# One of eight channel chunks of a 31-tap convolution, moved from TensorE to VectorE in six of eight passes

**Profiler page.** One profiled execution on the slowest core, in us unless ns is written; L12 is line 12 of the kernel. 1 busy time (PEld: TensorE's weight loads), 2 busy tenths in 40 slices (PEclk: granted clock), 3 DMA queues, 4 the chain that ended last, 5 costly groups with the idle time before them and its releaser, 6 DMA issues.

```text
span 4331.6 us, 72957 instructions; the slowest of 8 cores (4301.6 to 4331.6 us)
## 1 busy us (share of the span) xinstructions
PE 4194.7 (97%) x25420; PEld 1952.2 (45%) x25420; DVE 2076.8 (48%) x3275; ACT 1584.4 (37%) x2586; POOL 203.7 (5%) x549
## 2 busy tenths in 40 slices
PE   7999999999989999999999999999999999999998
PEld 3444444444434444444444444444444444444443
DVE  3574444654345543464454643346434554346534
ACT  3254232362422622326252452325333362233622
POOL 0100000100000000100001000010001000010000
PEclk9999999999999999999999999999999999999999
DMA  9886778865787313452154522453235621345212
GB/s 162 153 174 141 160 195 187 179 142 147 165 216 191 116 69 110 143 152 98 69 191 124 149 71 78 145 156 111 78 112 180 147 108 69 124 138 157 85 69 93
DMA packets 194405, 579.63 MB, mean 134 GB/s; under 512 B 34976, under 2 KB 107136, under 8 KB 150528
## 3 DMA queue, kind: packets, MB, share of 16 engines
q1 hardware_dynamic: 159920, 387.12, 30.8%
q0 software_dynamic: 23104, 112.07, 14.1%
q10 hardware_dynamic: 11024, 75.76, 4.9%
HBM read 526.76 MB, written 128.05 MB: 151 GB/s over the span
## 4 chain that ended last, share of the span: by engine, by line
PE 85%; DMA 5%; DVE 3%; ACT 3%; issue 3%; SPq 0%; ACTq 0%; DVEq 0%; another core or an unknown queue 0%; POOL 0%; POOLq 0%
PE ps L616 56%; PE ps L588 14%; PE ps L791 5%; PE ps L1193 4%; PE ps L1012 4%; DMA tmp_t<-xp 1%; DMA glp<-tmp_t 1%; ACT ya L251 1%; ACT tmp_t L251 1%; DVE tmp_t L257 1%; DMA gls<-tmp_t 1%; DVE tmp_t L254 1%; PE ps L680 1%; PE ps L1078 1%; DVE co L254 1%
## 5 line engine op out<-in xcount | busy, mean ns | idle before, releaser
L616 PE MATMUL ps<-hT,wring 128*128 128x512 bf16 x9088 | 2049.0, 380 | 12.7 <-DVE tmp_t L254 7.0
L616 PEld LDWEIGHTS ps<-hT,wring 128*128 128x128 bf16 x9088 | 877.8, 98 | 1074.4 <-issue 46.1
L254 DVE TENSOR_TENSOR tmp_t<-ps,tmp_t 128x512 f32<-128x512 f32 (+1 forms) x756 | 480.6, 638 | 1289.2 <-PE ps L616 1139.1
L251 ACT ACTIVATE tmp_t<-ps 128x512 f32<-128x512 f32 (+3 forms) x966 | 552.3, 586 | 913.6 <-PE ps L616 603.5
L588 PE MATMUL ps<-hT,wring 128*128 128x512 bf16 x3200 | 729.8, 382 | 15.1 <-ACT tmp_t L251 12.0
L251 ACT ACTIVATE tmp_t<-ps,pc 128x512 f32<-128x512 f32 (+1 forms) x432 | 277.8, 647 | 968.9 <-PE ps L616 910.8
L588 PEld LDWEIGHTS ps<-hT,wring 128*128 128x128 bf16 x3200 | 305.5, 98 | 359.8 <-issue 25.4
L251 ACT ACTIVATE tmp_t<-co 128x512 bf16<-128x512 f32 x256 | 157.4, 629 | 472.9 <-DVE co L261 460.6
L254 DVE TENSOR_TENSOR tmp_t<-tmp_t 128x512 f32<-128x512 f32 (+2 forms) x292 | 188.5, 646 | 183.9 <-ACT tmp_t L251 167.7
L791 PE MATMUL ps<-wring 128*32 128x512 bf16 (+1 forms) x4608 | 243.4, 363 | 33.3 <-DVE tmp_t L254 11.9
L1193 PE MATMUL ps<-wring,co 128*128 128x512 bf16 x1024 | 232.3, 385 | 14.1 <-DVE tmp_t L254 14.1
(11 more groups left out here) (105 smaller groups left out, 2401.1 us busy)
## 6 DMA issues: line engine op xcount, KB each, us to landing
wring<-wbf SPq DMA_DIRECT2D x196, 1024.0 KB, 5.8
wring<-wblk POOLq DMA_DIRECT2D x76, 1024.0 KB, 14.3
wbf<-wring ACTq DMA_DIRECT2D x68, 1024.0 KB, 7.5
wring<-glp SPq DMA_DIRECT2D x288, 135.0 KB, 4.5
wring<-cwd SPq DMA_DIRECT2D x128, 256.0 KB, 5.2
tmp_t<-xp SPq DMA_DIRECT2D x56, 512.0 KB, 6.9
tmp_t<-x SPq DMA_DIRECT2D x32, 512.0 KB, 5.5
wring<-glp SPq DMA_DIRECT2D x96, 134.8 KB, 5.1
```

The lines of the kernel that those rows point to most:

```text
L251: S.op("act", lambda e: e.activation(out=out, in_=in_, func=func, **kw), reads=reads, writes=writes)
L254: S.op(eng, lambda e: e.tensor_tensor(out=out, in0=in0, in1=in1, op=op), reads=reads, writes=writes)
L616: ins = e.matmul(outs[i], lhsT=wk(sl[i], kk, jj * 128), rhs=rr[i][:, kk, 0:NT], start=(kk == 0), stop=(kk == 7))
```

**Starting point.**

- time, median of 3 runs: 4324.3 us (4318.98 to 4787.37)
- the profiled execution: its time: 4333.21 us
- the profiled execution: span of the slowest core (core 5): 4331.6 us
- spans of the eight cores: 4301.6 to 4331.6 us
- TensorE busy / weight loads: 4194.7 us (97%) / 1952.2 us (45%)
- VectorE busy: 2076.8 us (48%)
- ScalarE busy: 1584.4 us (37%)
- GpSimd busy: 203.7 us (5%)
- granted TensorE clock, mean: 0.991 of full speed
- chain of waits that ended last: TensorE 85%, DMA 5%, VectorE 3%, ScalarE 3%, issue 3%
- the convolution's matmuls (line 791): 4,608 matmuls, 243.4 us busy

**Reference program.**

```python
def mixer_layer(x, prev_a, prev_b, ...):
    h = rmsnorm(x, norm_g)
    proj = jnp.einsum("btd,de->bte", h, w_in)          # 1024 -> 13 x 1024 columns
    ...
    # branch A: short gated convolution, 3 taps
    conv_a_out, new_a = causal_dwconv(prev_a, a_c * a_x, conv_a_w)
    y_a = a_b * conv_a_out * jax.nn.silu(a_z)
    # branch B: Conformer convolution module, 31 taps, each channel by itself
    glu = b_in[..., :W_B] * jax.nn.sigmoid(b_in[..., W_B:])
    conv_b_out, new_b = causal_dwconv(prev_b, glu, conv_b_w)
    y_b = jax.nn.silu(layernorm(conv_b_out + conv_b_b, ln_b_g, ln_b_b)) * jax.nn.silu(b_z)
    # branch C: chunked spatial-gating MLP
    ...
    m = sum over k of sigmoid(g_k + gate_b[k]) * (y_k @ w_branch[k])
    return x + m @ w_out
```

**Change tried.** In the six passes without the sample, chunk 0 of both tiles leaves the ring and TensorE. Its GLU rows with the 30 columns before them are read back from DRAM as one bf16 row per channel, and VectorE multiplies and adds tap after tap into the f32 output `co`, 31 instructions for each tile; the first adds the bias as well. The taps lie in a queue: each step of stage_glu issues three, each step of the second half-loop of stage_a two, and the chunk's turn in the convolution issues what is left of it. The row buffers and the tap weights lie in the space of the sample, which is free from the third pass on.

```diff
--- before.py
+++ after.py
@@ -402,6 +403,7 @@
                 P.tile = {"t0": tiles[2 * pr], "t1": tiles[2 * pr + 1], "s": None}
                 P.groups = [[TL[0], SS], [TL[1]]] if pr == 0 else [[TL[0]], [TL[1]]]
                 P.pend = {}
+                P.ew = ((0, 0), (1, 0)) if pr > 0 else ()
                 P.sq = "sp" if pr == 0 or len(passes) == 2 else "pool"
                 passes.append(P)
         for pi, P in enumerate(passes):
@@ -440,8 +442,9 @@
 
             def K(T, *js, P=P):
                 for j in js:
-                    P.kitem[(T, j)] = len(ring)
-                    ring.append(("K", P, (T, j)))
+                    if (T, j) not in P.ew:
+                        P.kitem[(T, j)] = len(ring)
+                        ring.append(("K", P, (T, j)))
 
             W(("bg", 0), ("ba", 0), ("bg", 1), ("ba", 1))
             for h in range(2):
@@ -695,6 +698,55 @@
             return i
 
 
+        ew_taps = []
+        ew_j = sorted({j for P in passes for _, j in P.ew})
+        EW_E = "dve"
+        assert off[0] == 2052
+
+        def ew_w(l, j, k):
+            o = 600 + ew_j.index(j) * DEPTH * KB + l * KB + k
+            return smp[:, o:o + 1]
+
+        def ew_weights():
+            for n, j in enumerate(ew_j):
+                o = 600 + n * DEPTH * KB
+                DMA(smp[:, o:o + DEPTH * KB], cwe[j], (), ("xw",) + HR(SS) + RA(SS, "ya") + RA(SS, "yb"), "xw", eng="pool")
+
+        def ew_start(P, T, j):
+            l, seg = P.l, TL[T]
+            q, ti = P.tile[seg.k]
+            i = P.ew.index((T, j)) % 2
+            xe = smp[:, 272 * i:272 * i + 272].bitcast(BF16)
+            z = KB - 1 if ti == 0 else 0
+            if z:
+                S.op("dve", lambda e: e.memset(xe[:, 0:z], 0.0), reads=("xw",), writes=(("xe", i, 0),))
+            o = (((l * n_seq + q) * NCH + j) * 128) * GROW + ti * TS_ + z
+            rd = [("glp", l, q, ti, j)] + ([("glp", l, q, ti - 1, j)] if ti else [])
+            DMA(xe[:, z:KB - 1 + TS_], bass.AP(glp, o, [[GROW, 128], [1, KB - 1 + TS_ - z]]), rd + ["xw"],
+                (("xe", i, 1),) if z else (("xe", i, 0), ("xe", i, 1)), "xe%d" % i, eng="pool")
+            rx = (("xe", i, 0), ("xe", i, 1), "xw")
+            acc, ra = seg.co[:, j, 0:TS_], CO(seg, j)
+
+            def first():
+                S.op(EW_E, lambda e: e.tensor_scalar(out=acc, in0=xe[:, 0:TS_], scalar1=ew_w(l, j, 0), scalar2=pcol(l, j, R_CBB),
+                                                     op0=ALU.mult, op1=ALU.add), reads=rx + ("pc",), writes=ra)
+
+            def tap(k):
+                S.op(EW_E, lambda e: e.scalar_tensor_tensor(out=acc, in0=xe[:, k:k + TS_], scalar=ew_w(l, j, k), in1=acc,
+                                                            op0=ALU.mult, op1=ALU.add), reads=rx + ra, writes=ra)
+            ew_taps.append(((T, j), first))
+            for k in range(1, KB):
+                ew_taps.append(((T, j), lambda k=k: tap(k)))
+
+        def ew_pop(n):
+            for _ in range(min(n, len(ew_taps))):
+                ew_taps.pop(0)[1]()
+
+        def ew_flush(key):
+            while any(k == key for k, _ in ew_taps):
+                ew_pop(1)
+
+
         def glu_gate(grp, pg, t1):
             for seg in grp:
                 ACT(tv(seg, t1), pg[seg.k][0], AF.Sigmoid, pg[seg.k][1], (TR(seg, t1),))
@@ -721,10 +773,14 @@
                        ra + (TR(seg, t1),), (R(seg, "gfin"),))
             tm.give(t1, t2)
             glu_done.add((P.i, T, j))
+            if (T, j) in P.ew:
+                ew_start(P, T, j)
 
         def stage_glu(P):
             l = P.l
             du = 0
+            if P.i == 2:
+                ew_weights()
             for T, grp in enumerate(P.groups):
                 gates = {}
                 for j in range(NCH):
@@ -751,6 +807,7 @@
                         t()
                     du += 1
                     bg_hook()
+                    ew_pop(3)
             assert not P.pend
             for grp in P.groups:
                 for seg in grp:
@@ -774,11 +831,14 @@
                         b = S.bank()
                         S.held.add(b)
                         self.held.append(b)
+                if (self.T, j) in P.ew:
+                    ew_flush((self.T, j))
+                    self.ca(j)
+                    return
                 n = P.kitem[(self.T, j)]
                 assert n in islot, ("conv not loaded", j)
                 slot = islot[n]
                 cw = cw_ap(slot)
-                cs = tm.one()
                 for seg in self.grp:
                     NT = seg.NT
                     b = S.bank()
@@ -793,10 +853,16 @@
                         return ins
                     PE(f, WR(slot), PSR(b))
                     TS(seg.co[:, j, 0:NT], bank_ap(b, NT), pcol(l, j, R_CBB), ALU.add, PSR(b) + ("pc",), CO(seg, j))
+                release(n)
+                self.ca(j)
+
+            def ca(self, j):
+                cs = tm.one()
+                for seg in self.grp:
+                    NT = seg.NT
                     ca = tb(seg, cs)
                     ACT(ca[:, 0:NT], seg.co[:, j, 0:NT], AF.Copy, CO(seg, j), (TR(seg, cs),))
                     ACT(ca[:, NT:2 * NT], seg.co[:, j, 0:NT], AF.Square, CO(seg, j), (TR(seg, cs),))
-                release(n)
                 self.pend.append((j, cs))
 
             def stats(self):
@@ -948,6 +1014,7 @@
                             wfree(P, ("az", h))
                             wfree(P, ("ab", h))
                         step()
+                        ew_pop(2)
             for grp in P.groups:
                 for seg in grp:
                     if seg.smp:
```

More of the change, by code:

```diff
@@ L189, in build_program @@
     cwq = din("cwq", (DEPTH, 128, 256))
+    cwe = din("cwe", (NCH, 128, DEPTH * KB))
     pcol_in = din("pcol", (128, NCH * DEPTH * NR))
@@ L1459, in make_in_maps @@
     shared["cwq"] = f(cbw.reshape(DEPTH, NM, NG, NCH, 4, 32).transpose(0, 2, 5, 3, 4, 1).reshape(DEPTH, 128, 256))
+    shared["cwe"] = f(g["conv_b_w"].reshape(DEPTH, KB, NCH, 128).transpose(2, 3, 0, 1).reshape(NCH, 128, DEPTH * KB))
     rows = np.concatenate([g["norm_g"][:, None], g["conv_b_b"][:, None], g["ln_b_g"][:, None], g["ln_b_b"][:, None],
```

**Estimate beforehand.** The prediction took TensorE to set the end in the changed passes. From 4324 us it took 22 for the removed matmuls and added 6 for waits at pass heads: 4308 us, 4294 to 4332 in 8 cases of 10.

**Outcome.** The edit hardly moved the run time (-0.44%).

The changed kernel takes 4305.77 us (median of 7 runs), the kernel before 4324.3 us; the ratio is 0.9956, with a 95% interval of 0.9944 to 0.9968, that is 14 to 24 us less. In some executions of a kernel one die or both run at a lower granted clock and the time is longer; the ratios here leave these executions out, comparisons of single dies leave out dies whose granted clock is under 0.985, and the last experiment has only two executions left to compare.

The account below looks back on a forecast made before the run.

Parts of the forecast that it names:

- the main cause: Convolution on TensorE in the changed passes: 12 chunks of 32 matmuls removed, 1.83 us each, 21.9 us, nearly all on the path.
- VectorE's 270 us of taps: On VectorE: 12 x 31 taps at 752 ns, about 280 us, 46 per pass.
- a GLU step with three taps: On VectorE: 2.26 us of taps plus 0.69 of product, 2.95 us, beside 3.6 us of TensorE projections; 0.65 to spare.
- The price of the head of the pass: At each changed pass's start: first tap waits 9 us for its row, PSUM covers 14; loss 1 us a pass, 6 in all.
- The strongest case against me: Row's round trip behind 22 us weight loads, VectorE too full: TensorE stops 8 us in six passes, 4350 us; no separate chance.
- the sum: Whole kernel: 4324 - 22 for matmuls removed + 6 for waits at the pass heads = 4308 us.
- what follows the convolution on TensorE waits for nothing: On TensorE behind the removed matmuls: no waiting work, so nearly all of their 21.9 us counts as gain.

Follow-up runs that it names:

- the last experiment: Changed kernel with the third pass's taps begun six steps later, four per step from the seventh: 4284.1 and 4291.55 us, 0.9936 of the kernel before.

**Why the prediction was right, and where two of its terms were not.**

The forecast was 4308 us, the time is 4305.77, and the main cause is the one it named: 384 matmuls less on TensorE, which sets the end. Two chunks of 32 take 3.45 us from their start to that of the next matmul, 1.73 us a chunk, so the twelve are 20.7 us; I had 21.9 from busy times. Computing these chunks twice, on TensorE and on VectorE, took 0.32% more than the kernel before, while on VectorE alone it took 0.44% less. Keeping the loads of the chunks and dropping only the matmuls took as little (0.9959 of the time before), so the loads are not the gain.

That VectorE's 270 us of taps fit beside TensorE was right. A tap took 748 ns (752 expected), a GLU step with three taps 2.97 us from product to product (2.95 expected) against TensorE's 3.4 (I had 3.6), and VectorE was 27.5 of 30 us busy with TensorE never waiting. With 30 of 31 taps left out the time was 0.9954 of the time before, with them 0.9956, the same within some 6 us.

The price of the head of the pass was mis-sized, in its amount and its place. I took 9 us for a row's way to memory and back, from the median of all transfers (4.6 us), 14 us for what the PSUM banks hold, and 1 us of loss in each of six passes. In five passes nothing reached TensorE: VectorE stood 4.6 to 9.4 us at their heads on two cores, and the banks reached 13.3 us. In the third, VectorE stood 19.95 us on the slowest core, TensorE stopped for 7.7 to 11.2 us by core and then ran for a while at the lower of its two clock levels, granted clock 0.50: 10.6 us in all on a core with a full record. The strongest case against me named transfers behind the weight loads, but for all six passes, and with VectorE too full to catch up; its 22 us were a transfer of the first pass, which is not changed, and the stop stayed (6.1 to 10.2 us) when 30 of the 31 taps were left out, so it is the wait for the row and not VectorE's load. Of the six passes only this one has such transfers at its head: it still loads f32 weights and writes their bf16 copies back to memory, 1 MB each, which later passes read. The kernel before already showed it, a GLU row of 17.0 us in that stretch; I read the median over the whole span instead of the stretch. Starting the taps of that pass six steps later removed the stop and took 0.9936 of the time before (two executions, without an interval), where the changed kernel has 0.9956.

One gain was missing in the sum. I wrote that what follows the convolution on TensorE waits for nothing, and that was so, but in front of it there was a wait: six times, once in each changed pass, the second chunk of tile 1 stood 1.9 to 2.3 us for a PSUM bank. Without chunk 0 there 0.2 us of it is left, about 10.3 us gained; with the matmuls put back beside the taps the six waits were there again, 11.6 us. The list of TensorE's waits had this line (11.9 us, six times) before the change; the group's idle time in the stretch that I used showed one of the six, 1.9 us, and I passed over it.

So the sum is 4324 - 20.7 - 10.3 + 10.6 = 4304 us. The two terms that I missed were of one size and opposite, and the good number owes something to that. What stays open is which of the transfers in that stretch hold up the row most. The tap weights, which the changed kernel's row waited for last, were not it alone: asked for by another queue, early, they left a stop of 5.8 to 11.0 us. The rows of the third pass are also written by SyncE and those of the five others by GpSimd; no run changed that, but SyncE's next row in the same pass, issued at 1250.4 us in the changed kernel, when the stop was over, landed after 2.5 us.

**What to carry to other kernels.**

Work can be moved from the engine that sets the end to one that is half idle at the full price of the first engine's time, even where the second becomes 90% busy, as long as its instructions wait for nothing: here 270 us of taps cost nothing beyond some 6 us of noise, and one 20 us wait for a row cost half of what the matmuls had brought. An in-order engine should get work that depends on a transfer some steps after the transfer's start, and the delay is to be read from the stretch in which it happens, not from the median of the whole run. Before pricing a removal, look through the list of waits for those in front of what is removed, and count how often each occurs.

**What the runs showed of the hardware that was not expected.**

The transfers of the GLU rows, most of about 130 KB, took 2.0 us at best and 4.7 in the median. A row written by SyncE in the stretch where the DMA engines were 0.9 busy or more with weights took 11.0 us in the changed kernel and 17.0 in the kernel before, and 31 KB issued there by GpSimd took 13.7 us. Behind a stop of 8.1 us on TensorE ten matmuls took 3.89 us, 389 ns each, at a granted clock of 0.50, where the stretch without a stop has 213 ns and 1.00: 2.5 us on top of the stop.
